# Moving the second layer's modulation sums out of the expert stage, with deeper rings in it

**Profile.** One profiled execution on the slowest core, in us unless ns is written; L12 is line 12 of the kernel. 1 busy time (PEld: TensorE's weight loads), 2 busy tenths in 40 slices (PEclk: granted clock), 3 DMA queues, 4 the chain that ended last, 5 costly groups with the idle time before them and its releaser, 6 DMA issues. The chain is left out here.

```text
span 4067.5 us, 62072 instructions
## 1 busy us (share of the span) xinstructions
PE 3751.5 (92%) x24967; PEld 3120.6 (77%) x24967; DVE 2477.3 (61%) x4079; ACT 1518.0 (37%) x2134; POOL 1740.2 (43%) x915
## 2 busy tenths in 40 slices
PE   7999997988999999888887889899899999989998
PEld 5777776868999999766666658788778886777887
DVE  6786866766999787577677762466436613543221
ACT  2545554232343555322222233443322224433221
POOL 2333332445666555666666504111134443323443
PEclk9999998999999999999999989999989999999999
DMA  4323335725777788888888713000026632212332
GB/s 173 104 101 104 104 99 186 243 90 174 232 228 218 273 300 301 293 318 326 332 323 328 260 42 102 7 3 3 17 83 217 208 93 88 66 51 83 96 98 87
DMA packets 255697, 656.50 MB, mean 161 GB/s; under 512 B 21432, under 2 KB 122424, under 8 KB 246496
## 3 DMA queue, kind: packets, MB, share of 16 engines
q1 hardware_dynamic: 215136, 493.83, 36.4%
q0 software_dynamic: 36864, 134.23, 9.0%
q10 hardware_dynamic: 3456, 25.17, 1.8%
HBM read 590.15 MB, written 63.00 MB: 161 GB/s over the span
## 5 line engine op out<-in xcount | busy, mean ns | idle before, releaser
L1782 POOL TENSOR_TENSOR peer_wl<-peer_wf,peer_wh 128x1024 fp32r<-128x1024 f32 x272 | 664.1, 2442 | 408.3 <-ACT peer_wh L1800 406.3
L2311 POOL TENSOR_TENSOR ff_wl<-ff_wf,ff_wh 128x1024 fp32r<-128x1024 f32 (+1 forms) x136 | 317.6, 2336 | 451.2 <-ACT ff_wh L2378 451.2
L1800 ACT ACTIVATE peer_wh<-peer_wf 128x1024 fp32r<-128x1024 f32 x272 | 287.5, 1057 | 534.4 <-DMA peer_wf<-in_u 272.9
L1920 PE MATMUL peer_y<-peer_xh,peer_wh 128*128 128x384 f32 (+1 forms) x1152 | 402.5, 349 | 33.5 <-ACT peer_aout L1815 24.0
L1955 PE MATMUL peer_y<-peer_wh,peer_twh 128*128 128x512 f32 x768 | 320.6, 417 | 114.6 <-DVE peer_twl L2173 113.8
L1922 PE MATMUL peer_y<-peer_xh,peer_wl 128*128 128x384 f32 (+1 forms) x1152 | 395.5, 343 | 0.0
L1921 PE MATMUL peer_y<-peer_xl,peer_wh 128*128 128x384 f32 (+1 forms) x1152 | 395.4, 343 | 0.0
L616 POOL TENSOR_TENSOR br_wl<-br_wf,br_wh 128x1024 fp32r<-128x1024 f32 x80 | 198.4, 2480 | 379.0 <-ACT br_wh L814 379.0
L2378 ACT ACTIVATE ff_wh<-ff_wf 128x1024 fp32r<-128x1024 f32 (+1 forms) x136 | 140.8, 1035 | 519.8 <-PE ff_acc L2340 345.1
L1956 PE MATMUL peer_y<-peer_wh,peer_twl 128*128 128x512 f32 x768 | 311.5, 406 | 0.0
L1957 PE MATMUL peer_y<-peer_wl,peer_twh 128*128 128x512 f32 x768 | 310.2, 404 | 0.0
(11 more groups left out here) (631 smaller groups left out, 8967.8 us busy)
## 6 DMA issues: line engine op xcount, KB each, us to landing
peer_wf<-in_u SPq DMA_DIRECT2D x128, 512.0 KB
peer_wf<-in_v SPq DMA_DIRECT2D x128, 512.0 KB
ff_wf<-in_w_gu SPq DMA_DIRECT2D x88, 512.0 KB, 3.5
br_wf<-in_w_in SPq DMA_DIRECT2D x80, 512.0 KB, 3.3
acts<-peer_aout SPq DMA_DIRECT2D x128, 192.0 KB
gates<-peer_gout SPq DMA_DIRECT2D x12, 2048.0 KB
peer_gout<-gates SPq DMA_DIRECT2D x32, 768.0 KB
peer_gout<-acts SPq DMA_DIRECT2D x128, 192.0 KB, 3.8
```

The costliest lines, as they stand in the source:

```text
L1782: nc.gpsimd.tensor_tensor(wl[:, t % SLOTS], wf[:, t % 2], wh[:, t % SLOTS], ALU.subtract).then_inc(w_low, 1)
L1800: nc.scalar.activation(wh[:, t % SLOTS], wf[:, t % 2], ACT.Copy).then_inc(w_high, 1)
L1920: nc.tensor.matmul(out, wh[:, slot, k], xh[:, k, 0:n], start=(k == 0), stop=False)
L2311: nc.gpsimd.tensor_tensor(wl[:, u % SLOTS, 0:n], wf[:, u % SLOTS, 0:n], wh[:, u % SLOTS, 0:n], ALU.subtract).then_inc(w_low, 1)
```

**Starting point.**

| | us |
|---|---|
| median of 3 runs | 4079.27 |
| the runs | 4072.76 to 4079.47 |
| profiled execution, its own time | 4069.2 |
| its span, first to last instruction | 4067.5 |

**Computes.**

```
mod = silu(c) @ w_ada + b_ada               # first block: shift1, scale1, gate1, shift2, scale2, gate2
mod = silu(c_2) @ ada_w[i] + ada_b[i]       # second block, i = 0 and 1: sh1, sc1, g1, sh2, sc2, g2

q = (tb @ w_query).reshape(-1, 8, 2, 128)   # 8 heads; top 16 of 128 keys in each half, top 16 of the 256 pairs
eidx, g = ...                               # for each token and head 16 experts of 16384, and a softmax over them
act = gelu(einsum('thkd,td->thk', expert_u[eidx], tb))
out = einsum('thk,thkd->td', g * act, expert_v[eidx])
```

**Modification.**

- `mix_phase` does 24 halves in place of 16: the eight added ones belong to the second block's first layer (columns 0 to 2047: `sh1` and `sc1`), one behind each of tiles 21 to 28.
- `rwkv_project_phase` does the other 8 chunks of 512 columns: 32 loads of 512 KB on SP, in a ring of 3; 64 steps on DVE, put behind inputs 12, 20 and 23 of the mixing; and 32 one-column matmuls on PE behind 8 of the 24 tiles.
- The expert stage loses its 24 loads, 96 steps, 48 one-column matmuls and the bias.
- `wf` has 3 buffers: `load(t)` waits for the subtraction of tile t-3.
- Gathered v rows have a ring of 7: three buffers of their own and the four of the u rows, which are free once all dots are done. The gather of row j stands behind tile `value_row_tile(j-7)+3`, three early ones behind value tiles 4 to 6. Rows are added from tile 9 on in place of 17.
- Eight more dots are done before the value part: in the last 8 tiles of the score part POOL issues two gathers of u for each tile.
- The gates are read for 8 tiles at a time (1.5 MB in runs of 1024 bytes), the first buffer in `C.H`.

```diff
-MIX_ADA = 16
+MIX_ADA = 24
+MIX_FIRST_ADA = 16
...
-            return range(0)
-        return range(MIX_ADA * (t - 1) // LAST_ADA, MIX_ADA * t // LAST_ADA)
+            late_half = MIX_FIRST_ADA + t - LAST_ADA - 1
+            return range(late_half, late_half + 1) if MIX_FIRST_ADA <= late_half < MIX_ADA else range(0)
+        return range(MIX_FIRST_ADA * (t - 1) // LAST_ADA, MIX_FIRST_ADA * t // LAST_ADA)
...
+                    if h == MIX_FIRST_ADA:
+                        pe.wait_ge(mod_ready, 1)
...
+                    csil = C.csil[:, 0:8] if h < MIX_FIRST_ADA else C.csil[:, 8:16]
+                    ada_half_sums(nc, link, asum[:, h % 2], part[:, h % PARTS], aw[:, h % RING], csil, weighted)
...
-                    dve.wait_ge(summed, MIX_ADA)
-                    link(nc.vector.tensor_tensor(C.mod[:, 16:48], mods[:], C.v("b_ada", 16, 32), ALU.add))
+                    dve.wait_ge(summed, MIX_FIRST_ADA)
+                    link(nc.vector.tensor_tensor(C.mod[:, 16:48], mods[:, 0:32], C.v("b_ada", 16, 32), ALU.add))
+                    dve.sem_inc(mod_ready, 1)
...
+                dve.wait_ge(summed, MIX_ADA)
+                link(nc.vector.tensor_tensor(C.mod[:, 48:64], mods[:, 32:48], C.v("b_ada", 48, 16), ALU.add))
+                link(nc.vector.tensor_scalar(C.mod[:, 56:64], C.mod[:, 56:64], 1.0, None, ALU.add))
...
-U_RING = V_RING = 4
+U_RING = 4
+EARLY_V = 3
+V_RING = EARLY_V + U_RING
 SIDE_DOTS = 8
-V_FROM = 17
+V_FROM = 9
...
-VALUE_DOTS = GATE_DOTS + GATE_TILES + SCORE_TILES - GATE_AT - GATE_TILES
+VALUE_DOTS = GATE_DOTS + GATE_TILES + 2 * (SCORE_TILES - GATE_AT - GATE_TILES)
...
-        at = HEAD_TILES * (i + 1) + m + (3 if m < U_RING else 5) if j < GATE_DOTS else j + 32
+        if j < GATE_DOTS:
+            at = HEAD_TILES * (i + 1) + m + (3 if m < U_RING else 5)
+        elif j < GATE_DOTS + GATE_TILES:
+            at = j - GATE_DOTS + GATE_AT
+        elif j < VALUE_DOTS:
+            at = GATE_AT + GATE_TILES + (j - GATE_DOTS - GATE_TILES) // 2
+        else:
+            at = SCORE_TILES + j - VALUE_DOTS
         if at == t:
             found.append(("u", j))
     for j in range(SLOTS_TOKEN):
-        if SCORE_TILES + (value_row_tile(j - V_RING) + 4 if j >= V_RING else V_FROM - 1) == t:
+        if j < EARLY_V:
+            at = 4 + j
+        elif j < V_RING:
+            at = V_FROM + (j - EARLY_V) // 2
+        else:
+            at = value_row_tile(j - V_RING) + 3
+        if SCORE_TILES + at == t:
...
-    SLOTS, BANKS = 4, 2
+    SLOTS, BANKS, LOADS = 4, 2, 3
...
-    A_RING = 4
+    A_RING, G_TILES = 4, 8
...
-        gin = [words[:, 4 * DENSE * r:4 * DENSE * r + 4 * DENSE].rearrange("p (b i t) -> p b i t", i=4, t=GATE_BLOCK)
-               for r in range(2)]
+        gin = [x[:, 0:G_TILES * DENSE].rearrange("p (b i t) -> p b i t", i=G_TILES, t=GATE_BLOCK)
+               for x in (C.H[:].rearrange("p k n -> p (k n)"), words)]
...
-            return rows[:, r] if r < 2 else words[:, 6144 + D * (r - 2):6144 + D * (r - 1)]
+            if r >= EARLY_V:
+                return u_row(r - EARLY_V)
+            return words[:, 6144 + D * (r - 1):6144 + D * r] if r else rows[:]
...
-                    if t >= 2:
-                        sp.wait_ge(w_low, t - 1)
+                    if t >= LOADS:
+                        sp.wait_ge(w_low, t - LOADS + 1)
...
-                    if e % 4 == 0:
-                        g = e // 4
+                    if e % G_TILES == 0:
+                        g = e // G_TILES
                         if g >= 2:
-                            sp.wait_ge(weighted, 4 * (g - 1))
-                        sp.dma_start(gin[g % 2], io["gates"][:, :, 4 * g:4 * g + 4].rearrange("b p i t -> p b (i t)")
+                            sp.wait_ge(weighted, G_TILES * (g - 1))
+                        sp.dma_start(gin[g % 2], io["gates"][:, :, G_TILES * g:G_TILES * g + G_TILES
+                                                             ].rearrange("b p i t -> p b (i t)")
...
-                    if e % 4 == 1 and (e - 21) // 4 in range(PIECES):
-                        n = (e - 21) // 4
-                        if n >= 2:
-                            sp.wait_ge(stepped, 4 * (n - 1))
-                        sp.dma_start(C.H[:, 4 * (n % 2):4 * (n % 2) + 4], ada_piece(io, 1, n)
-                                     ).then_inc(piece_loaded[n % 2], 16)
...
-                    if j == 2:
+                    if j == 1:
                         for r in range(2):
                             pool.wait_ge(gates_stored[r], 16 * (BLOCKS // 2))
+                    if j == EARLY_V:
+                        pool.wait_ge(dotted, SLOTS_TOKEN)
...
-                pe.wait_ge(stepped, 12 * KT)
-                mod_columns(0)
...
-                for c in range(1, 12):
-                    last = mod_columns(c)
-                last.then_inc(columns_s, 1)
...
-                    if step_at(e) is not None:
-                        c, k = divmod(step_at(e), KT)
-                        n = 2 * c + k // 4
-                        if k % 4 == 0:
-                            dve.wait_ge(piece_loaded[n % 2], 16 * (n // 2 + 1))
-                        if k:
-                            dve.wait_ge(stepped, KT * c + k)
-                        ada_step(nc, part_of(c), part_of(c), C.H[:, 4 * (n % 2) + k % 4], C.csil[:, 8:16], k
-                                 ).then_inc(stepped, 1)
...
-                add_bias(nc, C, link, 1, banks[:, 4, 0:48])
...
+    ADA_RING, ADA_PARTS, ADA_CHUNKS_HERE, ADA_AT = 3, 2, 8, 4
+    SUMS_AFTER = {12: range(0, 3), 20: range(3, 6), 23: range(6, 8)}
+    COLUMNS_AFTER = {5: 0, 6: 1, 8: 2, 13: 3, 14: 4, 15: 5, 20: 6, 22: 7}
...
+        asum, mods = sacc[:, 0:2], sacc[:, 2, 0:4 * ADA_CHUNKS_HERE]
...
+                pairs = 4 * ADA_CHUNKS_HERE
+
+                def load_pair(n):
+                    if n >= ADA_RING:
+                        sp.wait_ge(stepped, 2 * (n - ADA_RING + 1))
+                    c, h = divmod(n, 4)
+                    sp.dma_start(aw[:, n % ADA_RING], io["w_ada"][12 + ADA_AT + c][:, 2 * h:2 * h + 2]
+                                 ).then_inc(ada_loaded[n % ADA_RING], 16)
...
+                    for n in range(pairs * (t - 3) // 18, pairs * (t - 2) // 18):
+                        if 0 <= n < pairs:
+                            load_pair(n)
...
+                def chunk_sums(c):
+                    if c >= ADA_PARTS:
+                        dve.wait_ge(columns_s, c - ADA_PARTS + 1)
+                    for k in range(KT):
+                        n = 4 * c + k // 2
+                        if k % 2 == 0:
+                            dve.wait_ge(ada_loaded[n % ADA_RING], 16 * (n // ADA_RING + 1))
+                        if k:
+                            dve.wait_ge(stepped, KT * c + k)
+                        ada_step(nc, asum[:, c % 2], part[:, c % ADA_PARTS], aw[:, n % ADA_RING, k % 2], C.csil[:, 8:16], k
+                                 ).then_inc(stepped, 1)
...
+                    if j in SUMS_AFTER:
+                        dve.wait_ge(small_kept, 4)
+                        for c in SUMS_AFTER[j]:
+                            chunk_sums(c)
+                dve.wait_ge(columns_s, ADA_CHUNKS_HERE)
+                link(nc.vector.tensor_tensor(C.mod[:, 64:96], mods, C.v("b_ada", 64, 32), ALU.add))
+                link(nc.vector.tensor_scalar(C.mod[:, 80:88], C.mod[:, 80:88], 1.0, None, ALU.add))
...
+                    if t in COLUMNS_AFTER:
+                        c = COLUMNS_AFTER[t]
+                        pe.wait_ge(small_kept, 4)
+                        pe.wait_ge(stepped, KT * (c + 1))
+                        for m in range(4):
+                            last = nc.tensor.matmul(mods[:, 4 * c + m:4 * c + m + 1],
+                                                    part[:, c % ADA_PARTS, m * P:(m + 1) * P], C.ones[:, 0:1],
+                                                    start=True, stop=True)
+                        last.then_inc(columns_s, 1)
...
```

More of the change, by code:

```diff
@@ L1891, in _ @@
                         side_gelu(SIDE_SPLIT, SLOTS_TOKEN)
-                act.wait_ge(stepped, 12 * KT)
                 for n in range(0, len(PAIRS_Y), 2):
@@ L1961, in add_values @@
                         last.then_inc(projected, 1)
-                def mod_columns(c):
-                    for n in range(4):
-                        last = nc.tensor.matmul(banks[:, 4, 4 * c + n:4 * c + n + 1], part_of(c)[:, n * P:(n + 1) * P],
-                                                C.ones[:, 0:1], start=True, stop=True)
-                    return last
                 for k in range(KT):
```

50 lines of the change are left out of this document (21 added, 29 removed).

**Effect.** The kernel now needs 2.3% less time.

The changed kernel takes 3988.28 us (median of 4 runs, 3988.02 to 3991.6), the one before 4079.37 (median of 4, 4072.76 to 4085.92): a ratio of 0.9774, 95% interval 0.9762 to 0.9786. Faster by 2.3%. The prediction said 3942, range 3895 to 4015. The medians differ by 91 us; the profiled executions differ by 81 us (spans 4067.5 and 3986.3 us, own times 4069.2 and 3988.02), because the profiled one of before is 10 us under its median. What follows explains the 81.

A forecast was written before the change was run, and what follows sets the result against it. No engine is full; late transfers, too few in flight, stop PE in the value part. Value -128, score -14, layer norm -2, mixing +3.7, projections +8.4: -132 from 4069.2, 3937; half of 10 us added, 3942; range 3895 to 4015.

The forecast's parts named there:

- its main term: Value part: 688 us to become 560, 4.37 a tile, gain 128 us; bounds 526 and 640.
- The DMA bound: Value part: 185.5 MB at 334 GB/s, the rate at a DMA share of 0.93, take 555 us.
- the signs that the prediction named: Profile: value part 540 to 580 us, DMA share 0.90 or more, clock at least 0.97, row waits under 30 us, among others.
- Rival 1: Value part: PE sets the pace if DMA goes fuller than 0.93; part 530 us, kernel 3912; chance 0.13.
- rival 3: Value part: 1.5 MB gate reads ahead of weight tile and activations stop PE, 150 us, kernel 4092; chance 0.05.
- the 166 us: Value part: time beyond PE's own 522 of 688 us, put down to late transfers and a lowered clock.
- The 571 us "if every tile collides": Value part: DVE's time, 4.46 us a tile, if `weights` collides with POOL's subtraction in each tile.
- The -20 for evictions: Score part: third weight buffer issues loads one subtraction earlier, cutting PE's 24.0 us of eviction waits; bounds 0 and -35.
- The "+3" for the double gathers: Last 8 score tiles: POOL needs 4.8 us against PE's 4.1; 5.8 us, part covered by four slots, +3.
- The "+3" for the longer read of the gates: End of score part: the first value tile waits for the longer read of the gates, +3 us.
- The columns' 7.4 us: Projections: 8 chunks of columns on PE, 2 x 0.46 us each, all count because PE is the bound: +7.4.
- The "+1" for all else: Projections: first 24 DVE steps, 18.1 us, sit in an 18.61-us wait, their pairs landing late: +1.

The follow-up runs named there:

- experiment 9: Changed kernel with each 8-tile group of gates read in two halves of the blocks, four tiles apart; 3954.09 us, ratio 0.9696.
- experiment 12: Changed kernel with gates read in two halves, projections' sums and pairs laid into DVE's holes, two columns one tile later; 3950.88 us, ratio 0.9684.
- experiment 1: Kernel before, with the second layer's modulation left out of the expert stage (24 loads, 96 steps, 48 one-column matmuls); 4039.62 us.
- experiment 6: Changed kernel with two weight buffers in the score part, three only in the value part; 4002.42 us, ratio 0.9816.
- experiment 7: Changed kernel with one gather of u a tile again in the last 8 score tiles, 8 dots back in the value part; 3990.77 us, ratio 0.9789.
- experiment 2: Changed kernel with 2 weight buffers in the expert stage in place of 3; 4077.19 us.

**Why the prediction was right in its main term, and where it wasn't.**

The prediction had a gain of 137 us, and 91 were measured. 3988 lies inside its range of 3895 to 4015, but outside the narrower one of its main forecast (3915 to 3975). The value part, its main term, was 7 us from the forecast. The score part and the projections were 28 and 13 us off, both to the slow side and both outside the bounds given for them; only the width of the whole range took them in.

**What bounds the value part.** The DMA bound, "at the best share that a hundred microseconds show, 0.93", gave 555 us, and with a start of 5 us 560 for a part that took 566.0, by the wrong road. The DMA engines can't have been held at 334 GB/s: they do 363 GB/s when loads are issued in time, and the part then takes 534.5 to 536.1 (experiments 9, 12), which is PE's 522 and 12 to 14 us more, 10 of them in the first eleven tiles. Of the signs that the prediction named, the length (566), the share (0.90), the clock (0.98) and DVE's waits for rows came as said, and ACT's for v tiles didn't (87.2 us, not under 50): that was the one that pointed at the bursts. Of the signs for other stages PE's waits for evictions (12.8 us, not under 8) and the projections' tiles (151.6, not 140 to 143) failed. Rival 1 had the pace right (530), and what kept the changed kernel from it was rival 3's bursts, 566.0 - 536.1 = 30 us. Forecast and result agree because the burst cost about what the false ceiling did. The prediction itself had said "No engine is full; transfers come late, with too few in flight", and then took the share of that same state as what the engines can do. The clue was in the rows: a share of 0.93 stood beside waits for transfers of 0.5 MB, and a mean over a hundred microseconds can't tell an engine that is full from one with holes. The Trainium skill, page "HBM Reference", section "Specifications (TRN2)", has some 425 GB/s for a core that streams alone; the highest rate in a value part here is 363 to 365 over 21 to 100 us, so the trace neither reaches that figure nor needs it, but it stood on the right side of 334.

**Three buffers and seven rows.** The prediction declined to split the 166 us between them. The runs do: 82.8 us for the third weight buffer, 18.5 for the rows, 35.5 for the traffic and DVE's steps together, which experiment 1 takes out at once. They don't add exactly (35.5 + 82.8 + 18.5 - 30 = 107 against 121), since each was measured with other things around it and each length moves by up to 13 us. That the 151 us of DVE's waits for rows were the smaller part is what the chain of the prediction ("DVE stands in `add_row`") would not have told: a wait that is seen ends where another begins.

**The steps on DVE.** Right: the collision fell on `weights` (1891 and 1808 ns, expected near 1500 or more), and DVE held its pace. The 571 us "if every tile collides" were no bound: in experiment 9 the part is 536 us, with POOL's subtraction in each of the 128 tiles and a mean of 1.92 us for `weights`, not the 2.7 of that sum. The Trainium skill, page "SBUF — State Buffer", section "Who interferes with whom", says that a DVE instruction with two SBUF inputs contends with a GpSimd instruction that reads SBUF. The trace agrees: 0.56 us for `weights` with POOL idle, 2.79 beside a subtraction of 2.39.

**The score part: wrong sign.** It was to be 14 us shorter and is 14 longer (5 longer than in experiment 1, whose score part is that of before and took 778.4 us). The -20 for evictions doesn't show in the waits: PE's waits for them went from 24.0 to 12.8 us, and 17.4 us of waits for `wl` came beside them. Three waits of the changed kernel and of the one before:

```profile
PE peer_y L1928 <- POOL peer_wl L1791: 17.4, 7, 5.5
...
PE peer_y L1928 <- ACT peer_aout L1824: 12.8, 10, 1.9
```

```profile
PEld peer_y L1920 <- POOL peer_wl L1782: 17.4, 3, 11.0
```

In the kernel before, the weight loads of PE had already stood 11.0 us for `wl` where its matmuls stood 10.8 for the eviction. So PE was, as it seems, waiting for the same late tile under another name; between tiles 88 and 136, away from the heads and the end, the change saved 5 us by the profiles (290.6 and 285.8). What the third buffer alone is worth in the whole time, 14 to 17 us in experiment 6, is not found in the profile. The "+3" for the double gathers counted only what their issuing takes of POOL (0.95 us each) and left out that a ring of four rows sends every gather back to a dot product on DVE, and that to a landed gather: 10.2 us (experiment 7). The "+3" for the longer read of the gates was nothing here. The heads moved by 5.3 us, for which the prediction had no term; whether PE or DVE holds them isn't shown (PE is busy 384 and DVE 366 of their 410 us).

**The projections: mis-sized, 21.6 for 8.4.** The columns' 7.4 us are in the trace (about 0.92 in eight intervals). The "+1" for all else was 14: 10 for the one `load_pair` that stood ahead of a weight tile, some 4 for sums that ended at 2367.6, while PE was in tile 8 and wanted its later inputs. The text had the sentence that names it ("If it is late, ... SP's `load_pair` holds the next tile"), but took +1, and its upper bound of +20 came from stops on DVE, not from this. An 18.1-us sum in an 18.6-us hole, fed by a ring of three, had no reserve.

**Mixing and layer norm.** +5.7 for +3.7 and -0.7 for -2, within the bounds given. Neither was tested by itself.

**What to carry to other kernels.**

A DMA share below 1.0 in a stage that waits for transfers need not be a ceiling (here 0.93 and then 0.99): find whether the engines are full or have holes, and see what was issued late before each hole. A large read on a queue ahead of small urgent ones has to be no longer than the buffers cover, here 0.75 MB yes and 1.5 MB no; fewer and longer reads of the gates bought nothing and cost 25 to 32 us. Before a load is put on a queue behind a wait, find the time at which that wait ends, and what stands behind it.

**What the hardware showed that was not expected.**

A tiny operation can be held for several of another engine's. DVE's subtraction of 128x64 elements (softmax) took 225 to 275 ns eight times in the kernel before, and in the changed one 226 to 5508 ns (duration min/median/max):

```profile
L2097 DVE TENSOR_TENSOR peer_soft<-peer_top x8: 226/3150/5508, 942.1 to 1321.5; 128x64 f32<-128x64 f32 x8
```

One of 3.14 us starts at 1066.63 and ends at 1069.77, with POOL's 2.40-us subtraction from 1067.28 to 1069.68; those of 5.5 us end behind two such subtractions in a row. It started first by the record and still ended last. With two weight buffers in the score part (experiments 2 and 6) it was back at 266 ns or less in all eight, and the heads were no shorter (410.7 and 416.1 us), so here it cost the kernel nothing that could be seen. That is neither of the two theories of experiment 2, which had the short operation and shorter heads together.

After a stop of 7.41 us TensorE ran for 6 us at a granted clock of 0.50, 1.2 GHz, so the stop cost about 10 us in all.
